# Out-projection of the mLSTM part, first tile: products taken by halves of the tokens, each half with its own wait

## What was changed

The wait for all five steps (`s_hmd`) goes out of `unit`. The first tile after the mLSTM, which was four units of six matmuls, is now written by `wom_first`: for the tokens 0 to 287 all twelve matmuls after a wait for three steps, then for the tokens 288 to 575 twelve matmuls after a wait for all five. The matmuls are the same 24, with the same operands; the unit loop goes on with the second tile.

```diff
@@ unit
                     pe.wait_ge(s_lo, g + 1)
                     if s == S_WOA:
                         pe.wait_ge(s_ao, NC * (l + 1))
-                    if s == S_WOM:
-                        pe.wait_ge(s_hmd, NP * (l + 1))
@@ after unit
+            def wom_first(l):
+
+                g, t = SLOTS * l + S_WOM, TILES * l + tile_of(S_WOM)
+                pe.wait_ge(s_lo, g + 1)
+                pe.wait_ge(s_evac, t - 1)
+                for a in range(2):
+                    pe.wait_ge(s_hmd, NP * (l + 1) if a else NP * l + -(-HALF // P))
+                    for k in range(4):
+                        lhs = lambda w: w[:, g % 2, k * 2 * P:k * 2 * P + P]
+                        for n, (w, mov) in enumerate(((w_hi, hid_h), (w_hi, hid_l), (w_lo, hid_h))):
+                            ins = M(acc[t % 2][:, a, :], lhs(w), mov[:, 4 + k, a * HALF:(a + 1) * HALF],
+                                    start=k == 0 and n == 0, stop=k == 3 and n == 2)
+                ins.then_inc(s_tile, 1)
@@ the end of the mLSTM
                 fill(l, "m", NP, 0)
-                for u in range(8 * S_WOM, 8 * S_MLP):
+                wom_first(l)
+                for u in range(8 * S_WOM + 4, 8 * S_MLP):
                     unit(l, u)
```

## The computation

```python
def layer(x, pos, C0, n0, m0, k_cache, v_cache, chunk_len,
          g1, w_in, gate_b, sink, mnorm_g, w_out, g2, w_up, w_down):
    h = rmsnorm(x, g1)
    z = h @ w_in
    ...
    hm, C, n, m = mlstm_chunkwise(mq, mk * (M_HEAD_DIM ** -0.5), mv, ig, lf, C0, n0, m0, chunk_len)
    hm = rmsnorm(hm, mnorm_g.reshape(M_HEADS, M_HEAD_DIM)).reshape(B, T, M_W)
    hm = hm * jax.nn.sigmoid(mo.astype(jnp.float32))
    mix = jnp.concatenate([attn.astype(x.dtype), hm.astype(x.dtype)], axis=-1)
    x = x + mix @ w_out
    u = rmsnorm(x, g2) @ w_up
    x = x + jnp.square(jax.nn.relu(u)) @ w_down
```

## Where the time went without the edit

| | |
|---|---|
| time, median of 3 runs | 1382.89 us (1381.49 to 1383.03) |
| the profiled execution's own time | 1382.44 us |
| its span in the profile | 1380.6 us |
| TensorE busy with matmuls | 1329.5 us, 96% |
| VectorE busy | 921.5 us, 67% |
| ScalarE busy | 617.0 us, 45% |
| TensorE's share of the chain that ended last | 83% |
| TensorE idle before matmuls of line 1508 with nothing visible to wait for ("issue") | 3.9 us in 2 places, the longest 2.0 us |
| granted TensorE clock, mean | 0.989 |

### Profiler output for the unedited kernel

The page is one execution under the profiler, slowest core; times in us unless marked ns, Lnnn a source line. Parts: engine busy times, 40 slices in busy tenths (PEclk is TensorE's granted clock), DMA queues, the critical chain, the costliest instruction groups (busy, mean ns, idle before and its releaser), DMA issues.

```text
span 1380.6 us, 24715 instructions
## 1 busy us (share of the span) xinstructions
PE 1329.5 (96%) x10047; PEld 1289.9 (93%) x10047; DVE 921.5 (67%) x1448; ACT 617.0 (45%) x1050; POOL 80.2 (6%) x67
## 2 busy tenths in 40 slices
PE   5999999998999999999999999999899999999997
PEld 5999898898999999999999989888799999999997
DVE  5666787689558467376666777867965754846833
ACT  4324334457527237156242333344671651732732
POOL 2000001100000000000510000110000000000033
PEclk8999999999999999999999999999999999999999
DMA  6321121022213223132252221212222222221311
GB/s 196 92 68 62 62 62 38 24 78 92 92 62 114 74 88 122 61 91 91 62 121 67 62 92 32 62 31 78 61 92 67 88 93 92 91 91 61 122 61 69
DMA packets 116167, 109.20 MB, mean 79 GB/s; under 512 B 21932, under 2 KB 110452, under 8 KB 115956
## 3 DMA queue, kind: packets, MB, share of 16 engines
q1 hardware_dynamic: 109888, 104.60, 24.9%
q10 hardware_dynamic: 6196, 3.45, 0.9%
HBM read 104.24 MB, written 3.81 MB: 78 GB/s over the span
## 4 chain that ended last, share of the span: by engine, by line
PE 83%; DVE 5%; issue 5%; ACT 3%; POOL 1%; DMA 1%; SPq 0%; POOLq 0%; ACTq 0%; DVEq 0%
PE psum L1508 54%; PE psum L1780 8%; PE psum L1782 8%; PE psum L1781 8%; DMA stage<-in_w_in 1%; DVE z L1138 1%; PE psum L1618 1%; PE psum L1738 1%; POOL nq L490 1%; PE psum L1649 1%; PE psum L1645 1%; DVE x L1030 0%; PE psum L1636 0%; ACT w_hi L521 0%; PE psum L1638 0%
## 5 line engine op out<-in xcount | busy, mean ns | idle before, releaser
L1508 PE MATMUL psum<-hid_h,w_hi 128*128 128x288 f32 x1280 | 278.5, 299 | 3.9 <-issue 3.9
L1508 PE MATMUL psum<-hid_h,w_lo 128*128 128x288 f32 x1280 | 275.2, 297 | 0.0
L1508 PE MATMUL psum<-hid_l,w_hi 128*128 128x288 f32 x1280 | 275.2, 297 | 0.0
L1508 PEld LDWEIGHTS psum<-hid_h,w_hi 128*128 128x128 f32 x1280 | 207.0, 190 | 5.0 <-issue 4.4
L1508 PEld LDWEIGHTS psum<-hid_h,w_lo 128*128 128x128 f32 x1280 | 207.3, 190 | 0.0
L1508 PEld LDWEIGHTS psum<-hid_l,w_hi 128*128 128x128 f32 x1280 | 207.2, 190 | 0.0
L1418 DVE TENSOR_TENSOR tmp<-psum,rms 128x576 f32<-128x576 f32 x64 | 48.5, 757 | 192.0 <-PE psum L1508 191.9
L1508 PE MATMUL psum<-xh,w_hi 128*128 128x288 f32 x736 | 164.5, 305 | 7.7 <-ACT x L571 7.7
L752 ACT ACTIVATE w_hi<-stage 128x1024 fp32r<-128x1024 f32 x64 | 67.7, 1058 | 218.8 <-PE psum L1508 218.8
L1508 PE MATMUL psum<-xh,w_lo 128*128 128x288 f32 x736 | 158.5, 297 | 0.0
L1508 PE MATMUL psum<-xl,w_hi 128*128 128x288 f32 x736 | 158.3, 297 | 0.0
(11 more groups left out here) (312 smaller groups left out, 2635.3 us busy)
## 6 DMA issues: line engine op xcount, KB each, us to landing
stage<-in_w_up SPq DMA_DIRECT2D x32, 1024.0 KB, 5.5
stage<-in_w_down SPq DMA_DIRECT2D x32, 1024.0 KB, 5.0
stage<-in_w_in SPq DMA_DIRECT2D x18, 1024.0 KB, 5.2
stage<-in_w_in SPq DMA_DIRECT2D x16, 256.0 KB, 4.5
stage<-in_w_out SPq DMA_DIRECT2D x8, 512.0 KB, 6.4
stage<-in_w_out SPq DMA_DIRECT2D x4, 1024.0 KB, 5.0
z<-in_x_prompt SPq DMA_DIRECT2D x4, 512.0 KB, 5.9
out<-z SPq DMA_DIRECT2D x4, 512.0 KB, 3.7
```

The lines of the kernel that those rows point to most:

```text
L1508: ins = M(acc[t % 2][:, a, :], lhs(w), mov[:, k, a * HALF:(a + 1) * HALF], start=first and n == 0, stop=last and n == 2)
```

## Measured

The edit hardly moved the run time (-0.46%).

| | before | after |
|---|---|---|
| time, median of 7 runs each | 1382.95 us (1380.4 to 1384.5) | 1376.23 us (1374.67 to 1379.94) |
| ratio | | 0.9954, 95% interval 0.9943 to 0.9965 |
| the profiled execution's own time | 1382.44 us | 1374.67 us |
| its span | 1380.6 us | 1372.8 us |
| TensorE busy with matmuls | 1329.5 us | 1325.6 us, 97% |

The kernel became faster, by 6.4 us after the ratio (4.8 to 7.9 us by its interval). The profiled execution of the changed kernel is the fastest of its seven, 1.6 us under their median, so a difference read between the two traces is somewhat larger than the gain of the medians.

What follows compares the result with a forecast made beforehand. TensorE was taken to bound the kernel, apart from one hole per layer; 2.5 us gained per layer, about 1.8 if the clock still falls, entered as 2 x 2.2 = 4.4 us off 1382.9: 1378.5 us, range 1376.8 to 1380.9.

Steps and rivals of the forecast that it cites:

- The hole and what ends it: Ahead of the out-projection's first tile: 1.97 us idle per layer waits for the fifth step; the first half's twelve matmuls fill it.
- The new wait: Second tile of the out-projection waits for the add freeing its accumulator, 944.82 to 945.55, and starts at about 945.6.
- The clock behind this hole: After the out-projection hole: clock of 0.51 from 944.5 to 947.7 goes away, as smaller holes should not bring it down.
- What is kept behind the out-projection: Before the MLP's first products: VectorE nearly without a gap, so a few tenths may be lost; 2.2 us per layer counted.
- The step that failed: Later holes of about 1.5 us, such as at 973.86, are followed by matmuls at full pace.

## Afterwards

### Why the direction was right and the size too small

**The cause of the gain.** The main cause is TensorE's clock, about two thirds of the gain by estimate (4.3 of 6.4 us); about a third is useful work done while TensorE would have waited. In the kernel before TensorE stood idle for 1.97 us in each layer ahead of the out-projection's first tile, and its clock then fell. With this hole filled by twelve useless matmuls, and the tile done in full after the wait as before, the kernel took 1378.36 us against 1383.07, so 4.8 us by the ratio (2.9 to 6.8) come without any useful work moved: in its trace the granted clock stays at 1.00 behind the filled hole, which gives 1.5 us in each layer, and 1.3 us more come in the MLP of each layer. The changed kernel took 1376.23 us against 1382.95, 6.4 us less by the ratio. The useful half tile is the rest: per layer the start of the second tile moved by 2.56 us, of which the clock gives 1.5, and some 1.1 us are left, 2.1 us in two layers.

**The hole and what ends it.** It was forecast that the idle time of 1.97 us in each layer is the wait for the mLSTM's last 64 tokens, and that the first half's matmuls fill it. The kernel with the new order and the old wait shows the hole with its releaser, 2.02 us until VectorE's last write of hid_l, and takes 1383.05 us, as before. In the changed kernel 0.35 us of it are left.

**The new wait.** A wait of some 0.6 us for the add that frees the second tile's accumulator was forecast. It is there, with 0.37 us of idle time; the second tile starts 4.60 us after the last filling unit's last row, where the forecast had 945.6 - 941.0 = 4.6 us.

**The clock behind this hole.** It was forecast that the fall to 0.51 of the full clock, seen for 3.2 us shortly after the hole, goes away when only small holes are left. So it was in the changed kernel's trace, which has a granted clock of 1.00 over the same matmuls. The eight filled holes of this kind, in four traced kernels, have no fall behind them, and six of the eight unfilled ones have. The Trainium skill, TensorE: Matmul & The Clock Gate, section "What's actually happening", says that the array's clock knows two states, 1.2 and 2.4 GHz, and that activity decides which; by that, the trace agrees, with 0.50 and 1.00 in whole windows. The section "Wait — 56ns, not 53.3ns?" of the same page puts matmuls N columns / 1.2 GHz apart at the low state, an estimate of 240 ns for 288 columns; the trace has 0.24 us. For the full clock the same section gives N / 2.4 GHz and 2.5 ns more, an estimate of 122.5 ns, where the trace has 0.13 us; the measurement decides.

**What is kept behind the out-projection.** The forecast took 2.5 us per layer down to 2.2, because VectorE is nearly without a gap before the MLP's first products. This step was wrong: 2.46 us of 2.56 arrive there. VectorE's last wait for TensorE ahead of that stretch ended at 951.56 us before and at 945.08 us after, which is 2.45 us earlier against the last filling unit's last row (941.01 and 936.98), and everything behind it moved along with the tiles. That accounts for 0.5 us of the miss.

**The step that failed.** The forecast said that later holes of about 1.5 us are followed by matmuls at full pace, and named the hole of 1.55 us ahead of the MLP's second product. That is true of this hole, but the forecast gave no term at all to the hole of 1.88 us, some 18 us later. Behind it the clock of the kernel before fell to 0.50 for at least 3.2 us in both layers, at a cost of 1.3 us each. In the changed kernel the hole is the same, 1.89 us, and in the profiled execution the fall is gone. With this hole filled by useless matmuls the kernel before became faster by 1.9 us (0.3 to 3.7 by the ratio's interval), and the changed kernel did not become measurably faster: 1376.59 us against 1376.23 in another series, where a gain of 1 us could have stayed unseen. So the sum lacked a term for a stretch that the change does not touch. Between the two profiled executions it is worth 2.7 us (1.3 in each layer). By the runs it is 6.4 - 5.0 = 1.4 us, the gain less the 2.5 us per layer at the out-projection, and the interval of the gain alone, 4.8 to 7.9 us, leaves that open between nothing and 2.9 us.

**Why that second fall went.** It does not follow from the length of the hole, and not from the hole ahead of it. In one execution of the changed kernel with 2.5 us of added work per layer, the same hole of 1.88 us had a fall behind it in the first layer and none in the second. In one of the kernel before with 1.07 us of added work per layer, the second layer had no fall behind the hole of 1.98 us and one behind that of 1.88 us. What the runs leave is the moment. The Trainium skill, TensorE: Matmul & The Clock Gate, section "What's actually happening", says that the window over which activity is watched runs freely and does not start with the kernel, so that the moment of a change differs; the traces agree in that the same hole was followed by a clock of 0.57 in one layer and of 1.00 in the other. It stays open why the moment was a good one in both layers of the changed kernel's profiled execution, and in how many of its other executions it was. Measured against the forecast, this part of the gain is luck: nothing in the change was made for it.

**The range.** It left no room for a second effect of the clock. The kernel before alone spreads from 1378.89 to 1385.14 us in 21 runs, and a stretch of low clock is worth 1.3 to 1.5 us, so a range of 4 us could hold two or three of them at most. The direction was right for the reasons given: the hole, its filling and the clock behind it.

### What to carry to other kernels

Where a busy TensorE has a hole of nearly 2 us, price the matmuls behind the hole by the granted clock of that stretch as well as the hole itself: here filling the hole with useless matmuls alone gave 4.8 us, more than the 2.1 us that the useful work in it gave, and a part of the 4.8 came from falls elsewhere that went along. Before forecasting a change that moves all that follows in time, list every stretch of low clock in the whole trace, and not only the one beside the change, and count each of them as something that can go or come. The kernel before, with such holes, spread over 6 us in 21 runs, so a difference of one fall needs many runs to be seen.

### What was not expected of the hardware

- Idle time of 1.88 to 2.02 us can be followed by a fall of the granted clock to 0.5 for at least 3.2 us, but is not always: in the eight profiled executions, those of before and after among them, it was in 13 of 20 cases at the two places, ahead of the out-projection's first tile and in the MLP. With 0.3 to 0.4 us left of the hole it was in none of 12.
- The fall does not begin with the hole but after it, and not at a fixed distance: in the kernel before TensorE ran again from 943.41 us and the matmuls went 0.13 us apart until 944.5 us, and only then 0.24 us. In the changed kernel with 2.5 us of added work per layer it began at once behind the hole in the MLP, at 326.38 us.
- The first in-projection has a hole ahead of the matmuls of line 1522, at about 31 us, whose length varies by itself. It was 2.05 to 2.09 us in three profiled executions, and each has a fall behind it; in the other five it was 1.31 to 1.67 us, and none has. So the length seems to count as well as the moment.
- Useless matmuls can make a kernel faster: with 24 more of them the kernel took 4.8 us less.
